# Expert panels of a two-block layer: two transfers of half a panel in place of four of a quarter

**Profile.** One profiled execution on the slowest core, in us unless ns is written; L12 is line 12 of the kernel. 1 busy time (PEld: TensorE's weight loads), 2 busy tenths in 40 slices (PEclk: granted clock), 3 DMA queues, 4 the chain that ended last, 5 costly groups with the idle time before them and its releaser, 6 DMA issues.

```text
span 3478.4 us, 67437 instructions
## 1 busy us (share of the span) xinstructions
PE 3398.6 (98%) x20692; PEld 3071.4 (88%) x20692; DVE 2266.4 (65%) x3642; ACT 1425.6 (41%) x2544; POOL 1528.0 (44%) x1085
## 2 busy tenths in 40 slices
PE   8999999999999999999999999999999899999999
PEld 6889998999888888888979999999999777777789
DVE  6779864755788888334745669322222688889885
ACT  1245455645544444556534420110000355555554
POOL 0027674555544444444515410688888211111114
PEclk9999999999999999999999999999999999999999
DMA  5444444565566665565433656999999999999965
GB/s 177 140 161 154 154 160 137 180 204 182 194 222 224 220 208 185 189 192 167 159 120 134 197 167 202 289 335 337 328 332 328 356 346 340 332 343 338 353 223 170
DMA packets 395926, 798.22 MB, mean 229 GB/s; under 512 B 68800, under 2 KB 68928, under 8 KB 378912
## 3 DMA queue, kind: packets, MB, share of 16 engines
q1 hardware_dynamic: 344304, 630.46, 54.6%
q0 software_dynamic: 51504, 166.19, 14.0%
HBM read 779.60 MB, written 16.88 MB: 229 GB/s over the span
## 4 chain that ended last, share of the span: by engine, by line
PE 44%; DVE 19%; POOL 13%; issue 10%; DMA 9%; ACT 2%; DVEq 2%; SPq 0%; ACTq 0%; POOLq 0%
POOL gates L3107 10%; DMA ring<-stream 8%; PE ps L728 7%; PE ps L721 7%; PE ps L725 7%; PE ps L688 5%; DVE arena L1464 3%; PE ps L838 2%; PE ps L842 2%; PE ps L839 2%; DVE wlo L517 2%; DVE wlo L2271 2%; DVE arena L1458 2%; DVE ps L1882 2%; DVE arena L1461 1%
## 5 line engine op out<-in xcount | busy, mean ns | idle before, releaser
L504 ACT ACTIVATE whi<-ring 128x512 fp32r<-128x512 f32 x1696 | 1037.0, 628 | 941.6 <-PE ps L728 284.1
L517 POOL TENSOR_TENSOR wlo<-ring,whi 128x512 fp32r<-128x512 f32 x458 | 611.9, 1338 | 731.4 <-ACT whi L504 730.6
L517 DVE TENSOR_TENSOR wlo<-ring,whi 128x512 fp32r<-128x512 f32 x448 | 425.0, 967 | 379.7 <-ACT whi L504 355.2
L761 PE MATMUL ps<-arena,ring 128*128 128x192 f32 x4096 | 666.0, 326 | 0.0
L761 PEld LDWEIGHTS ps<-arena,ring 128*128 128x128 f32 x4096 | 665.5, 190 | 0.2 <-issue 0.2
L3107 POOL DMA_INDIRECT gates<-arena x192 | 351.9, 1833 | 213.4 <-DVE arena L2230 155.2
L2378 ACT ACTIVATE arena<-ps 128x256 f32<-128x256 f32 (+5 forms) x307 | 116.6, 380 | 749.6 <-PE ps L761 564.1
L2271 DVE TENSOR_TENSOR wlo<-ring,whi 128x512 fp32r<-128x512 f32 x508 | 339.7, 688 | 72.9 <-ACT whi L504 57.6
L742 PE MATMUL ps<-xhl,whi 128*128 128x512 f32 x1408 | 384.5, 394 | 0.0
L721 PE MATMUL ps<-xhl,whi 128*128 128x256 f32 x1856 | 305.5, 287 | 2.3 <-ACT xhl L578 1.4
L728 PE MATMUL ps<-xhl,wlo 128*128 128x256 f32 x1856 | 299.9, 284 | 4.6 <-POOL wlo L525 2.1
(11 more groups left out here) (297 smaller groups left out, 5516.8 us busy)
## 6 DMA issues: line engine op xcount, KB each, us to landing
ring<-stream SPq DMA_DIRECT2D x2380, 256.0 KB, 4.0
gates<-arena POOLq DMA_DIRECT2D x16, 768.0 KB, 4.6
arena<-gates POOLq DMA_DIRECT2D x32, 384.0 KB, 9.1
gates<-arena POOLq DMA_INDIRECT x192, 6.2
res<-xT SPq DMA_DIRECT2D x4, 512.0 KB, 7.6
res<-xT POOLq DMA_DIRECT2D x1, 2048.0 KB, 11.0
outT<-res POOLq DMA_DIRECT2D x1, 2048.0 KB, 9.6
parked<-outT POOLq DMA_DIRECT2D x1, 2048.0 KB, 13.5
```

Source lines behind the costliest of these rows:

```text
L504: act.activation(quarters(whi, g), quarters(ring[:, n % SLOTS, :], g), ACT.Copy).then_inc(w_hi, 1)
L517: eng.tensor_tensor(quarters(wlo, g), quarters(ring[:, n % SLOTS, :], g), quarters(whi, g).bitcast(F32), ALU.subtract).then_inc(done, 1)
L761: mm = pe.matmul(ps[:, p % 4, 0:TD], slot(n, k), nxe[:, k * T:k * T + TD], start=(k == 0), stop=(k == KD - 1))
```

**Old kernel.**

| what | value |
|---|---|
| time, median of 3 runs | 3483.83 us (3479.95 to 3484.11) |
| profiled execution, its own time | 3480.06 us |
| profiled execution, span | 3478.4 us |
| PE busy | 3398.6 us, 98% |
| DVE busy | 2266.4 us, 65% |
| ACT busy | 1425.6 us, 41% |
| mean DMA rate over the span | 229 GB/s |
| L761 PE matmuls (eu) | x4096, 2049.0 to 2718.3 us |
| L2271 DVE subtractions (ev) | x508, 2726.1 to 3351.3 us |

**Reference program.**

```python
def block(args):
    xb, ib, gb = args
    act = jax.nn.gelu(jnp.einsum('tkd,td->tk', expert_u[ib], xb))
    return jnp.einsum('tk,tkd->td', act * gb, expert_v[ib])
```

**Modification.** Panels from the third of "eu" up to the two before "pg" (all of "eu" but two, all of "ev", and the two of "pp") are fetched as two transfers of 128 x 1024, and each half counts up the semaphore of its even quarter. A reader of an odd quarter waits for that semaphore too. A half of a slot is fetched anew only when both of its quarters have been used (in "eu" by TensorE, in "ev" by VectorE's subtractions, for which both `w_lo` semaphores are waited on). Later waits on the semaphores of odd quarters are lowered by the transfers that those did not count. Nothing is changed on the compute engines but what they wait for.

```diff
+        def moves_in_halves(n):
+            return PANELS["eu"] + SLOTS <= n < PANELS["pg"]
+
         def wait_landed(eng, n, q, i=None, per=0):
-            eng.wait_ge(landed[4 * (n % SLOTS) + q], turn(i, 16 * per // SLOTS, 16 * (n // SLOTS + 1)))
+            count = 16 * (n // SLOTS + 1)
+            if moves_in_halves(n):
+                q -= q % 2
+            elif q % 2 and n >= PANELS["pg"]:
+                count -= 16 * ((PANELS["pg"] - PANELS["eu"]) // SLOTS - 1)
+            eng.wait_ge(landed[4 * (n % SLOTS) + q], turn(i, 16 * per // SLOTS, count))
...
             def fill(n, quarter=None, i=None):
                 src = stream[n] if i is None else stream[bass.ds(i * 2 + n, 1)].rearrange("a p n -> p (a n)")
+                if moves_in_halves(n):
+                    for q in (0, 2) if quarter is None else (quarter - 1,):
+                        part = slice(q * QUARTER, (q + 2) * QUARTER)
+                        sp.dma_start(ring[:, n % SLOTS, part], src[:, part]).then_inc(landed[4 * (n % SLOTS) + q], 16)
+                    return
                 for q in range(4) if quarter is None else (quarter,):
                     sp.dma_start(quarters(ring[:, n % SLOTS, :], q), quarters(src, q)).then_inc(landed[4 * (n % SLOTS) + q], 16)
...
-                if split == 2:
-                    for q in range(4):
-                        if q < 3:
+                if split != 1 or moves_in_halves(n):
+                    for q in (1, 3) if moves_in_halves(n) else range(4):
+                        if is_split(n - 2):
+                            per = 4 if split == 1 else 2
+                            for k in range(q // 2 * 2, q + 1) if moves_in_halves(n) else (q,):
+                                sp.wait_ge((w_lo_pool, w_lo_dve)[k % 2], turn(i, per, 2 * split_index(n - 2) + k // 2 + 1))
+                        elif q < 3:
                             sp.wait_ge(quarter_used, turn(i, 6, 3 * quarter_index(n - 2) + q + 1))
                         else:
                             sp.wait_ge(panel_done, turn(i, 2, n - 1))
```

**Estimate beforehand.** The prediction took TensorE as fully busy in eu (0 gain) and DMA transport as ev's limit. A 21 us saving in ev, cut to 12 us by later release, gave 3472 us, range 3448 to 3512 us.

**After the run.** The edit cost 1.0% of the run time.

The kernel became slower: 3517.76 us median (3513.03 to 3528.42, 4 runs) against 3483.97 us (3479.95 to 3484.26, 4 runs), a ratio of 1.0104 with a 95% interval of 1.0079 to 1.0128. That is 33.8 us more. The profiled execution after took 3528.42 us, the longest of the four, so its trace shows somewhat more loss than the median has.

A forecast was written before the change was run, and what follows sets the result against it.

The forecast's parts named there:

- In eu I count 0, with some risk.: First expert stage: TensorE busy all 650 us, no transfer late, so 0 gain; risk from releasing first halves a quarter later.
- The DMA engines are 95% busy: there the panels' transport is the limit.: Stage ev: panel transport sets the pace, at 4.90 us a panel, while TensorE is idle for 23.3 of 600 us.
- Halves save 3.4% of the engines' time, 21 us.: Stage ev: about 35,000 fewer packets at 9 ns save 320 of 9,600 us, 0.17 us a panel, 21 us over 127 panels.
- Less load shortens the landing: Stage ev: a quarter lands 7.3 us after issue, mostly queueing; lower DMA load was to shorten that; no size given.
- A half has 6.5 us: Stage ev: of two panel times, 9.8 us, copy, subtractions and half row take about 3.3, leaving 6.5 us for landing.
- cut to about half rather than undone: Stage ev: the later release of first halves reduces the 21 us gain to 12 us.
- The way to the other side: Stage ev: landings stay 7.3 us, half 0's loop takes 10.6 us, 0.4 us more a panel, ending near 3530 us; slower: 0.33.

**Why the prediction was wrong.**

I forecast 3472 us, 12 us faster, with 0.33 for slower; the kernel took 3517.76 us, 33.8 us slower and above my range, which ended at 3512 us.

**The main cause.** A slot's half is fetched anew only when both its quarters are used, and may be used only when all of it has landed, and with two slots nothing is in hand to cover the longer loop of fetch and use (a ring with more slots was not tried). With these two conditions alone, still in four transfers of a quarter, the kernel took 3667.17 us, 185.2 us more than before. Either alone cost as well: the late fetch 55.5 us (3537.51 us), the wait for a whole half 39.4 us (3521.38 us). Joining the two transfers brings most of it back, 3667.17 - 3517.76 = 149.4 us, and the rest, 33.8 us, is the result. What in the joined transfer brings it back, the longer rows or one issue and one landing in place of two, stays open.

**"In eu I count 0, with some risk."** This term for the first expert stage, eu, failed. With halves in the first stage alone the kernel took 3497.45 us, 15.5 us more, nearly half of the loss. I had read a TensorE that never waits as room to spare. The room was 9.15 us from a quarter's last use to its next, against landings of 5.5 us by the median and 8.3 us at most (of those in the trace); the change cut it to 7.85 us, and its landings run to 9.3 us. My reading held for the part of the stage ahead of the gathers of expert rows, where TensorE is still busy throughout; beside the gathers it was busy for 428.6 of 440 us, where it had been for all 440. In the profile after, TensorE's matmuls and weight loads wait for panels in this stage, which they never did before.

**"The DMA engines are 95% busy: there the panels' transport is the limit."** I carried this limit over to the changed kernel, and there it failed. After the change the engines were busy for 0.89 of a window in the second expert stage, ev, and the kernel was slower; with both conditions and four transfers they were busy for 0.78 and it was slower still. Time saved on the engines could not be won while the fetches waited for their slots. Whether transport was ev's limit before the change stays open: no run relieved the engines without making the loop longer.

**"Halves save 3.4% of the engines' time, 21 us."** The term was taken from two queues with rows of 2 and 8 KB, and solved for a fixed cost of a packet (solved again, the two rows give 10.6 ns where I wrote 9, and 3.9% where I wrote 3.4%). In ev the engines spent 45.5 us on a MB of panels after and 46.0 us before, 1% of the panels' time instead of the 5.5% that 3.4 of 62.0 points would be. In eu it came near: 45.5 us (55.2% of 10,240 us over 124.17 MB) against 48.1 us (60.2% over 128.14 MB), but TensorE had no idle time to be won there. The Trainium skill, page "DMA: Bandwidth & Descriptors", section "Bandwidth", has the rule to "Batch DMAs to ≥1 MiB for ≥75% of peak", beside figures for transfers issued from GpSimd. The transfers here, of 256 and 512 KB issued from SyncE, stay below that size; the traces agree as to the direction, by these 1 to 5% of engine time, while the kernel's time went the other way.

**"Less load shortens the landing"** is not shown as a cause. The landing in ev did shorten: a half landed 6.1 us after its issue; a quarter had taken 7.3 us by the incomplete landings of the trace before, and 6.8 us with halves in eu alone, where ev's fetches are as before. But with both conditions and four transfers, where the engines were least busy (0.78), a quarter still took 6.8 us (of the landings that the trace has). What I left out is what one landing is worth against two in the same loop: with both conditions, the later quarter of a half landed 7.0, 8.7 and 8.1 us after the first issue (medians of the three halves that the trace has whole), and the joined transfer of the same halves took 5.7, 5.7 and 7.2 us. By an estimate from these, 1.7 us less in a loop of two panels is 0.87 us a panel, 110 us over 127 panels; ev differs by 778.9 - 648.8 = 130 us between the two profiles. The lower granted clock that came with the idle TensorE there (0.95 of 2.4 GHz as a mean of a window in ev, against 0.99) may carry some of the rest; this was not tried.

**"A half has 6.5 us", and so the gain is "cut to about half rather than undone".** The 6.5 us was what two panel times left after copy, subtractions and half row. The median landing, 6.1 us, lies within it; but landings run from 4.1 to 9.6 us in ev, 81 of the 213 fetches between 2800 and 3340 us took more than 6.5 us, and TensorE's idle time grew from 23.3 to 43.1 of 600 us. So this loss was mis-sized: where I counted 12 us won in ev, some 18 us were lost (the 33.8 us less the 15.5 us of halves in eu alone). My sum compared medians, where the late ones pay. The way to the other side that I named, the loop of the first half, fits best in kind: two panels of ev went from 9.8 to 10.2 us (624.7 and 648.8 us over 127 panels). But it counted on landings that stay at 7.3 us, and on ev alone. Moving VectorE's second subtraction ahead of the half row, which frees the first half about 1.2 us sooner, gave 3513.3 us (ratio 1.0087, 1.0057 to 1.0117): too wide to say how ev's part divides between the release and the wait for a whole half.

**What to carry to other kernels.**

Before transfers out of a small ring are joined, work out for each stage the time from a buffer's last use to its next, and compare it with the longest landings of the trace, not with the median; a consumer that is never idle may have room for less than one more microsecond. A high busy share of the DMA engines does not say that time saved on them will be won: look at whether the fetches will wait for their buffers. And price a change of granularity by its parts, since here two costs that made 94.9 us singly made 185.2 us together and the joined transfer gave back 149.4 us.

**What the runs showed of the hardware.**

- Transfers of 64 partitions with rows of 4 KB took the DMA engines 65.1 us a MB in ev, those of 128 partitions with rows of 2 KB 48.2 us (the same two conditions, four transfers a panel), and the kernel with them took 3853.82 us. Halving the packets did not help where the partitions were halved with them.
- In ev one transfer of 512 KB landed sooner after its issue (6.1 us by the median, the engines 0.89 busy) than one of 256 KB (6.8 us with halves in eu alone, the engines 0.96 busy). In eu ahead of the gathers, at 0.6 busy, it landed later: 4.6 us after the change, 3.6 us for 256 KB before.
- TensorE's granted clock, as a mean of a window in ev, was 1.00 (2.4 GHz) before with TensorE idle for 23.3 of 600 us, 0.99 after with 43.1 of 600 us idle, and 0.95, a mean of stretches at 2.4 and at 1.2 GHz, with both conditions in four transfers and 94.6 of 540 us idle.
